# A gated-MLP convolution tap moved from ScalarE to VectorE for 56 of 352 column groups

### Which function is being tuned?

```python
DEPTH, SEQ, D_MODEL, D_FF = 2, 2048, 1024, 2816
for l in range(DEPTH):
    h = rmsnorm(x, g_mix[l])
    p = h @ w_in[l]            # conformer conv (width 31), gated unit, stick-breaking attention
    ...
    x = x + y @ w_out[l]
    h = rmsnorm(x, g_ffn[l])
    up = causal_dwconv(h @ w_up[l], ffn_conv_w[l], ffn_conv_b[l])   # width 3, 2*D_FF channels
    gate, val = jnp.split(up, 2, axis=-1)
    x = x + (jax.nn.silu(gate) * val) @ w_down[l]
return rmsnorm(x, g_final)
```

### Which lines change?

In panels 1, 2, 5 and 6, the groups with u % 3 == 2 (14 of 44, 56 in all) get their halo copy and first tap from VectorE, ahead of its other two taps, and ScalarE skips them. A counter of its own (`t0d`) follows these taps.

```diff
+def first_tap_dve(i, u):
+    return i in (1, 2, 5, 6) and u % 3 == 2
+
+DVE_TAPS = [(i, u) for i in range(8) for u in range(44) if first_tap_dve(i, u)]
+
+def first_tap(i, u):
+    n = sum(1 for p in DVE_TAPS if p <= (i, u))
+    return ("t0d", n) if first_tap_dve(i, u) else ("t0", 44 * i + u + 1 - n)
...
-                elif k == "ue":
+                elif k == "ue" and not first_tap_dve(i, s[2]):        # ScalarE
...
-                    e.wait_ge(sm["t0"], 44 * i + u + 1)                # VectorE
+                    if first_tap_dve(i, u):
+                        qd = u // 4
+                        e.wait_ge(sm["up"], 44 * i + u + 1)
+                        if i % 4 < 3:
+                            e.wait_ge(sm["co"], i - i // 4)
+                            e.wait_ge(sm["c2"], i - i // 4)
+                            e.tensor_copy(out=halo[:, u, :], in_=ps[:, b, 510:512]).then_inc(sm["ha"], 1)
+                        e.wait_ge(sm["sl"], 11 * i + max(qd - 1, 0))
+                        e.wait_ge(sm["pr"], 11 * i + max(qd - 1, 0))
+                        e.wait_ge(sm["gl"], 2 * min(i + 2, 8))
+                        e.wait_ge(sm["ys"], 2 * min(i + 2, 8))
+                        e.tensor_scalar(out=dst, in0=ps[:, b, :], scalar1=pvc(i, PV_FW + 88 + u), scalar2=pvc(i, PV_FB + u),
+                                        op0=ALU.mult, op1=ALU.add).then_inc(sm["t0d"], 1)
+                    e.wait_ge(sm[first_tap(i, u)[0]], first_tap(i, u)[1])
```

### Where does the old version spend its time?

One profiled execution on the slowest core, in us unless ns is written; L12 is line 12 of the kernel. 1 busy time (PEld: TensorE's weight loads), 2 busy tenths in 40 slices (PEclk: granted clock), 3 DMA queues, 4 the chain that ended last, 5 costly groups with the idle time before them and its releaser, 6 DMA issues.

```text
span 2440.7 us, 37502 instructions; the slowest of 8 cores (2425.7 to 2440.7 us)
## 1 busy us (share of the span) xinstructions
PE 2007.1 (82%) x9386; PEld 805.4 (33%) x9560; DVE 1613.7 (66%) x2686; ACT 1604.8 (66%) x2265; POOL 402.3 (16%) x333
## 2 busy tenths in 40 slices
PE   2759879987789878789778988898779887888797
PEld 1315323432224422225333533344223342222333
DVE  1575877479754688644896488757877467854583
ACT  1555668577875789894445467756888578989351
POOL 0001430012200022200230033100321001110022
PEclk9769989999999989899998999999989999899899
DMA  7618997655475333556665542353322431111433
GB/s 187 161 43 187 211 207 169 168 126 131 102 141 186 101 107 97 112 135 186 162 148 154 177 138 88 98 176 107 95 65 93 149 128 61 53 42 62 146 122 112
DMA packets 107051, 313.22 MB, mean 128 GB/s; under 512 B 12320, under 2 KB 13344, under 8 KB 106272
## 3 DMA queue, kind: packets, MB, share of 16 engines
q1 hardware_dynamic: 95904, 261.54, 33.3%
q0 software_dynamic: 10944, 49.29, 14.8%
HBM read 318.64 MB, written 66.06 MB: 158 GB/s over the span
## 4 chain that ended last, share of the span: by engine, by line
PE 41%; DVE 19%; ACT 17%; issue 15%; DMA 6%; SPq 1%; DVEq 1%; ACTq 1%; POOL 0%; POOLq 0%
PE ps L819 8%; PE ps L806 7%; PE ps L677 4%; ACT e L937 4%; ACT L836 4%; PE ps L735 3%; DVE acc L1178 3%; PE ps L666 3%; ACT f L943 3%; ACT sp L952 3%; PE ps L787 3%; DVE G L1220 3%; DVE G L1223 3%; DVE V L1220 3%; DVE V L1223 2%
## 5 line engine op out<-in xcount | busy, mean ns | idle before, releaser
L806 PE MATMUL ps<-hT,W 128*128 128x512 bf16 x2739 | 670.2, 394 | 113.1 <-DVE G L1223 72.5
L806 PEld LDWEIGHTS ps<-hT,W 128*128 128x128 bf16 x2816 | 265.8, 100 | 483.1 <-issue 228.2
L952 ACT ACTIVATE sp<-e 128x1024 f16<-128x1024 bf16 (+2 forms) x320 | 297.3, 929 | 151.1 <-DVE e L1148 147.4
L598 POOL TENSOR_TENSOR actb<-sl,V 128x1024 bf16<-128x1024 f32 x88 | 210.3, 2390 | 1079.7 <-ACT sl L1050 1010.7
L1178 DVE SCALAR_TENSOR_TENSOR acc<-hc,pv,acc 128x512 f32<-128x512 f32 x480 | 382.5, 841 | 0.0
L819 PE MATMUL ps<-actb,W 128*128 128x512 bf16 x1357 | 344.1, 392 | 10.2 <-issue 4.8
L937 ACT ACTIVATE e<-ps 128x1024 bf16<-128x1024 f32 (+2 forms) x320 | 285.6, 892 | 73.9 <-PE ps L719 37.5
L943 ACT ACTIVATE f<-ps 128x1024 bf16<-128x1024 f32 (+2 forms) x320 | 286.2, 894 | 32.3 <-PE ps L735 31.7
L735 PE MATMUL ps<-sp,chs 128*128 128x512 f16 (+3 forms) x640 | 185.4, 374 | 125.5 <-ACT sp L952 124.6
L1148 DVE TENSOR_SCALAR e<-e 128x1024 bf16<-128x1024 bf16 (+2 forms) x320 | 135.0, 422 | 228.9 <-ACT e L937 228.2
L1155 DVE TENSOR_TENSOR f<-e,f 128x1024 bf16<-128x1024 bf16 (+2 forms) x320 | 200.3, 626 | 119.4 <-ACT f L943 117.7
(11 more groups left out here) (108 smaller groups left out, 1984.6 us busy)
## 6 DMA issues: line engine op xcount, KB each, us to landing
W<-wb SPq DMA_DIRECT2D x252, 512.0 KB, 3.7
W<-wb SPq DMA_DIRECT2D x112, 352.0 KB, 3.0
xr<-xs SPq DMA_DIRECT2D x96, 256.0 KB, 4.6
W<-w POOLq DMA_DIRECT2D x36, 512.0 KB, 12.9
xr<-x SPq DMA_DIRECT2D x72, 256.0 KB, 5.1
wb<-W SPq DMA_DIRECT2D x36, 512.0 KB, 10.7
wb<-w POOLq DMA_DIRECT2D x36, 512.0 KB, 7.6
xs<-X SPq DMA_DIRECT2D x32, 256.0 KB, 4.5
```

The lines of the kernel that those rows point to most:

```text
L598: e.tensor_tensor(out=actb[:, 2 * qd:2 * qd + 2, :], in0=sl[:, :, :], in1=V2[qd % 2][:, :, :], op=ALU.mult).then_inc(sm["pr"], 1)
L806: ins = e.matmul(ps[:, b, :], lhsT=wt[:, 256 * kk + c:256 * kk + c + 128], rhs=hT2[:, kk, :], start=kk == 0, stop=kk == 7)
L952: e.activation(out=sp[g % 2][:, :, c0:512], in_=ee[g % 3][:, :, c0:512], func=AF.Ln, bias=1.0).then_inc(sm["ln"], 1)
```

### How long did it take before?

| what | before |
|---|---|
| median of 3 runs | 2441.94 us (2440.92 to 2472.34) |
| profiled execution: its own time | 2442.2 us |
| profiled execution: span of the slowest core | 2440.7 us |
| PE busy | 2007.1 us (82%) |
| DVE (VectorE) busy | 1613.7 us (66%) |
| ACT (ScalarE) busy | 1604.8 us (66%) |
| POOL (GpSimd) busy | 402.3 us (16%) |
| chain that ended last | PE 41%; DVE 19%; ACT 17%; issue 15%; DMA 6% |

### What did the forecast say?

VectorE and ScalarE were taken to share the pace, VectorE full in panel 1; 2 x 11 + 2 x 5 = +32 us, some coming back through TensorE's clock and shorter bank waits, gave 2470 us, range 2449 to 2490.

### Faster or slower?

Change in run time: +1.4%.

The kernel with the change is slower by 1.4%: ratio 1.0139 to the kernel before, 95% interval 1.0119 to 1.0159. Some executions of it ran with a lower TensorE clock on one die and are left out of the comparison, as is one of 2472.3 us before; the others took 2473.2 to 2477.2 us against 2440.9 to 2443.1 before, so the change costs about 34 us.

What follows compares the result with a forecast made beforehand.

Steps and rivals of the forecast that it cites:

- The price of a group: Panels 1, 2, 5, 6: VectorE gains a 0.16 us copy, 0.68 us pass, 0.1 us dependent step: about 0.95 us per group.
- ScalarE's saving: Per moved group, ScalarE loses 0.83 us: 0.05 from halo to tap and 0.78 for the tap.
- taps no longer waited for: Panels 1 and 5: 2 us taken off nearly 13 us of added VectorE work, leaving +11 us each.
- VectorE's pause beside a SiLU: Panels 2 and 6: four groups fall into VectorE's wait for exponentials; ten of 14 count, 9.5 us.
- The relief of ScalarE: Panels 2 and 6: ScalarE's shorter stretch gives back about 4 us of 9.5, leaving +5 us each.
- Panels 5 and 6 were to repeat 1 and 2: Panels 5 and 6 take the same costs as 1 and 2: +11 and +5 us.
- a higher clock: TensorE, less pressed, is granted a higher clock, giving back some of the +32 us; no separate size given.
- The strongest way to the other side: All four panels pay in full, logarithm waits for clamp: 53 us and more, about 2498 us; slower by over 2%: 0.11.

### Why the sum was right and its terms were not

The forecast was 2470 us, 32 us in the four up phases less a little that comes back; measured were about 2476 us and 33.7 us. An up phase is the stretch in which the 44 groups of a panel are worked off, from the start of the first third tap to that of the last; those of panels 1, 2, 5 and 6 took 145.0, 186.6, 146.4 and 182.7 us before and 154.7, 197.6, 153.4 and 188.7 us with the change.

The main cause of the outcome is the one forecast: each moved group adds 0.97 us to VectorE (a copy of 0.15 us, a pass of 0.80 us and the dependent step), VectorE's waits for ScalarE take in only part of it, and what ScalarE saves is mostly turned into waiting: of 37.5 us of busy time that it sheds, 7 to 8 us come back in the four phases. With VectorE's work added and ScalarE's left in place, the four phases grew by 41.1 us; with both, which is the change, by 33.7; with ScalarE's 56 taps dropped and nothing put on VectorE they shrank by 8.0. In panels 1 and 5, where VectorE had waited for ScalarE for only 5.8 of 145 and 6.4 of 146 us, the cause is its load: with ten steps of the convolution (about 14 us of VectorE's work) taken out of each phase, the change costs 5.4 us there instead of 16.7. In panels 2 and 6, where VectorE had waited 25.4 and 27.3 us, load is not all of it: with the same steps taken out, the change still costs 12.8 of 17.0 us.

On VectorE's own timeline (one core of each kernel, us) the change is made up of three terms:

| | panel 1 | panel 2 | panel 5 | panel 6 | sum |
|---|---|---|---|---|---|
| 14 groups at 0.97 us | +13.6 | +13.6 | +13.6 | +13.6 | +54.4 |
| its older operations | +0.4 | +4.4 | -1.0 | +3.4 | +7.2 |
| its waits for ScalarE | -4.2 | -8.4 | -5.4 | -8.9 | -26.9 |
| the three together | +9.8 | +9.6 | +7.2 | +8.1 | +34.7 |
| the phase on these cores | +10.1 | +10.5 | +7.2 | +8.2 | +36.0 |

Step by step:

- The price of a group, 0.95 us forecast from a copy of the same shape at 0.68 us, was 0.97. Its parts were off: the pass takes 0.80 us and not 0.68, and the halo copy overlaps the start of the pass. The Trainium skill, "VectorE: DVE Perf Modes", section on the TRN2 errata, gives 120 + FD/Accel cycles at 0.96 GHz for a pass from PSUM to SBUF, by which an estimate for 512 elements without acceleration would be 632 / 0.96 = 658 ns; the trace has 800 ns for this pass with two per-partition operands, and the trace decides. ScalarE's saving, forecast at 0.83 us a group, was 0.67 us of its busy time.
- In panels 1 and 5 nearly all of that was to lie on the path, less 2 us for taps no longer waited for, +11 us each: measured +9.7 and +7.0. The waits for ScalarE took in 4.2 and 5.4 us, not 2.
- In panels 2 and 6 four of 14 groups were to fall into VectorE's pause beside a SiLU, and ScalarE's shorter stretch to give back about 4 us, +5 us each: measured +11.0 and +6.0. This is the step that failed, in panel 2 by a factor of two. What the waits took in was about as forecast: 8.4 and 8.9 us, against 3.8 + 4 = 7.8. Missing from the sum was a cost: VectorE's older operations became slower there, the convolution's passes from 43.0 to 48.8 us in panel 2 and from 41.0 to 45.1 in panel 6; with all others counted it is 4.4 and 3.4 us.
- The relief of ScalarE, 4 us forecast for each of panels 2 and 6: with the taps dropped on ScalarE and nothing put on VectorE, panel 2 gained nothing and panel 6 4.2 us, and panels 1 and 5 gained 1.5 and 2.6, where none was expected.
- Panels 5 and 6 were to repeat 1 and 2: before the change they nearly did, with it they did not: 7.0 us against 9.7, and 6.0 against 11.0.
- TensorE, less pressed, was to be granted a higher clock, and banks to wait less for ScalarE: not so where it would have mattered. The granted clock went from 0.91 to 0.89 in panel 2 and from 0.91 to 0.88 in panel 6 and moved by 0.01 in panels 1 and 5, and TensorE waited more for VectorE's third tap (16.2 us before, 29.6 us after in panel 1). In panel 5 the eight cores with the change had a granted clock of 0.926 to 0.958, and all took 153.3 to 153.6 us, so there the clock did not set the length. In panel 6 it may have a part: the three cores at 0.909 to 0.929 took 186.4 to 187.9 us, the five at 0.875 to 0.891 took 188.7 to 191.8. What the lower clock costs there was not isolated.
- The strongest way to the other side, 56 groups paid in full at 53 us and the logarithm waiting for its clamp at each of them, did not come about in the sum. The wait itself did: 17.0 us more in panel 2, handed on to TensorE, which waited 29.4 us for the logarithm instead of 20.5. It is the likeliest source of what stays in panels 2 and 6 when VectorE's load is taken away; no run isolated it.

That the sum came out right owes something to luck. The forecast let waits and relief take in 2 x 2 + 2 x 7.8 = 19.6 us and older operations cost nothing; on the cores compared the waits took in 26.9 us and the older operations cost 7.2, which leaves 19.7. Seen by phases, panel 2's miss of +6.0 us and panel 6's of +1.0 were offset by panel 5's of -4.0 and panel 1's of -1.3.

The missing cost has a source in the trace. With ten groups a panel moved just ahead of each SiLU, VectorE's waits in panel 2 fell by 12.9 us, but the 58 convolution passes went from 43.0 to 51.0 us; with ten groups midway between SiLUs the waits fell by 1.8 us and the passes stayed at 43.0. The first cost 19.6 us in the four phases, the second 33.9. Two passes that take 1.41 us last 3.50 us when GpSimd's product of 2.43 us runs through them. In the kernel before and the change together, all 652 stretched passes of the convolution overlapped an elementwise operation of GpSimd, and none of the 6335 that overlapped none was stretched. By the Trainium skill, "SBUF — State Buffer", section "Who interferes with whom", VectorE instructions with two SBUF inputs contend with a GpSimd instruction that reads SBUF, for a port pair that is an exclusive lock. The trace agrees: the passes read both inputs from SBUF, the pair was late by 2.09 us and ended 0.54 us after the product, while the taps, which read one input from PSUM, kept their 743 to 749 ns in all kernels compared. The clamp reads a single tensor from SBUF and is stretched too, so two inputs from SBUF are not the only case.

### What carries over to other kernels?

Moving work from one engine to another pays by the receiver's waits for the giver in that stage, not by its idle share over the whole kernel: here those were about 6 us in 145 and 25 us in 187, 14 us were put in, and 4 and 8 us of it were taken in. If such a pause is to be filled, look first at what the other engines do in it, since a pause may be what keeps two engines that share something out of each other's way. And place the moved work by the pause: the same ten groups a panel cost 0.49 us each ahead of a SiLU and 0.85 us midway between two. To learn what a change costs once its engine has room, take the same load away from the kernel before as well and compare those two.

### What did the runs show of the hardware?

- A VectorE pass from PSUM with two per-partition scalar operands (multiply and add, 128x512 f32) takes 0.80 us, longer than a plain copy of that shape (0.68 us) and than a multiply-add with a tensor from SBUF (128x511, 0.745 us).
- VectorE operations on SBUF alone stretch when a GpSimd tensor operation runs with them: 3.50 us for 1.41 us across a product of 2.43 us, 1.37 us for 0.42 us beside a square of 1.05 us. The passes from PSUM did not change (743 to 749 ns; at most 753 ns in 2898 overlaps).
